# Gate products of an mLSTM layer in four column groups, values by token transposed, and rows of gate sums from scaled moving tiles

### Which function is being tuned?

```python
q_m = jnp.einsum('bshd,hde->bshe', hm(x_c), w_qk_m[0])
k_m = jnp.einsum('bshd,hde->bshe', hm(x_c), w_qk_m[1])
v_m = jnp.einsum('bshd,hde->bshe', hm(x_m), w_v_m)
qkv = jnp.concatenate([q_m.reshape(B, S, D_M), k_m.reshape(B, S, D_M), v_m.reshape(B, S, D_M)], axis=-1)
gates = (qkv @ w_if + b_if).astype(jnp.float32)          # 1536 x 8
i_pre, f_pre = jnp.split(gates, 2, axis=-1)
h = mlstm_chunkwise(f32(q_m), f32(k_m), f32(v_m), i_pre, jax.nn.log_sigmoid(f_pre))
...
b = jnp.cumsum(fc, axis=1).transpose(0, 2, 1)
Dm = jnp.where(tri, b[..., :, None] - b[..., None, :] + ic[..., None, :], -jnp.inf)
```

### What was edited?

Values by token are transposes of the finished values instead of products of their own. The gate products run after half a gate block; each head has 32 of the 128 columns of the array, with the weights of all four heads as its stationary tile, so that 8 of its 32 rows are wanted, and a product with a constant (`C_OWN`) adds up these rows while it transposes them. For the rows of gate sums VectorE multiplies the identity by the input gates and the triangle by the negated forget gates, adds them in halves, and TensorE multiplies the result by ones; only the first chunk's sum for the second chunk is still a product of its own.

```diff
+    for h in range(4):
+        c[40 * h:40 * h + 8, C_OWN:C_OWN + 8] = np.eye(8)
...
+        RULE, STEPS = U[:, 0:1024], U[:, 1024:2048]
...
             heads("mv", lambda h: wv[:, h, :], XM, lambda h: out("xm", l, h // 2))
+            heads("mq", lambda h: wqk[:, h, :], XC, lambda h: xc.at(l, h))
+            heads("mk", lambda h: wqk[:, 4 + h, :], XC, lambda h: xc.at(l, h))
+            t_gate(l, 3, (0,))
+            room = groups.take(T, "if", l)
+            for a, (name, src) in enumerate((("mv", VM), ("mq", QM), ("mk", KM))):
+                for h in range(4):
+                    T.wait_ge(*out(name, l, h // 2))
+                    k = 4 * ("mq", "mk", "mv").index(name)
+                    ins = t_mm(room[32 * h:32 * h + 32, 0:256], wif[:, k:k + 4, :], src[:, 256 * h:256 * h + 256],
+                               a == 0, a == 2)
+            ins.then_inc(*groups.fill("if", l))
             for t in range(2):
                 room = groups.take(T, "mvt", l, t)
                 for h in range(4):
-                    ins = t_mm(room[:, 128 * h:128 * h + 128], XM[:, 256 * h + 128 * t:256 * h + 128 * t + 128],
-                               wv[:, h, :], True, True)
+                    ins = T.q.transpose(room[:, 128 * h:128 * h + 128], VM[:, 256 * h + 128 * t:256 * h + 128 * t + 128],
+                                        ident)
                 ins.then_inc(*groups.fill("mvt", l, t))
-            heads("mq", lambda h: wqk[:, h, :], XC, lambda h: xc.at(l, h))
-            heads("mk", lambda h: wqk[:, 4 + h, :], XC, lambda h: xc.at(l, h))
-            room = groups.take(T, "if", l)
-            n = 0
-            for name, src in (("mv", VM), ("mq", QM), ("mk", KM)):
-                for h in range(4):
-                    T.wait_ge(*out(name, l, h // 2))
-                    w = wif[:, 4 * ("mq", "mk", "mv").index(name) + h, :]
-                    ins = t_mm(room[0:8, 0:256], w, src[:, 256 * h:256 * h + 256], n == 0, n == 11)
-                    n += 1
-            ins.then_inc(*groups.fill("if", l))
-            t_gate(l, 3)
+            t_gate(l, 3, (1,))
             room = groups.take(T, "ift", l)
             T.wait_ge(*out("if", l))
             for t in range(2):
-                ins = T.q.transpose(room[:, 8 * t:8 * t + 8], IFT[0:8, 128 * t:128 * t + 128], ident[0:8, 0:8])
+                ins = t_mm(room[:, 8 * t:8 * t + 8], IFT[:, 128 * t:128 * t + 128], CST[:, C_OWN:C_OWN + 8], True, True)
...
-            T.wait_ge(*forgets.at(l))
             for h2 in range(2):
                 room = groups.take(T, "rw", l, h2)
+                T.wait_ge(*ruled.at(l, h2))
+                t_mm(room[:, :], ones, RULE[:, 512 * h2:512 * h2 + 512], True, False)
                 for h in (2 * h2, 2 * h2 + 1):
-                    o = 256 * (h % 2)
-
-                    def col(v, t, c):
-                        return v[:, t, c:c + 1].to_broadcast([128, 128])
-                    t_mm(room[:, o:o + 128], col(IF, 0, h), ident, True, False)
-                    t_mm(room[:, o:o + 128], col(FNV, 0, h), tri, False, True)
-                    t_mm(room[:, o + 128:o + 256], col(IF, 1, h), ident, True, False)
-                    t_mm(room[:, o + 128:o + 256], col(FNV, 0, h), ones, False, False)
-                    ins = t_mm(room[:, o + 128:o + 256], col(FNV, 1, h), tri, False, True)
+                    o = 256 * (h % 2) + 128
+                    ins = t_mm(room[:, o:o + 128], FNV[:, 0, h:h + 1].to_broadcast([128, 128]), ones, False, h % 2 == 1)
...
# VectorE
-            v_copy(VT[:, 512:1024], ("mvt", l, 1), 512)
             v_copy(QM[:, 512:1024], ("mq", l, 1), 512, 0.5)
             v_copy(KM[:, 512:1024], ("mk", l, 1), 512, 0.5)
...
-            V.q.tensor_copy(IFT[0:8, :], groups.bank("if", l)[0:8, 0:256]).then_inc(*groups.empty("if", l))
+            V.q.tensor_copy(IFT, groups.bank("if", l)[:, 0:256]).then_inc(*groups.empty("if", l))
+            v_copy(VT[:, 512:1024], ("mvt", l, 1), 512)
             v_gate(l, 3)
...
+            V.q.tensor_tensor(rule, each(IF[:, :, 0:4]), every(ident), ALU.mult)
             V.wait_ge(*forget_exp.at(l, 1))
             V.q.scalar_tensor_tensor(FLV, fp, 0.0, lg, ALU.min, ALU.subtract).then_inc(*inputs.mark(l))
             V.wait_ge(*inputs.at(l))
             V.q.tensor_scalar(FNV, FLV, -1.0, None, ALU.mult).then_inc(*forgets.mark(l))
+            V.wait_ge(*forgets.at(l))
+            for h2 in range(2):
+                own = slice(2 * h2, 2 * h2 + 2)
+                V.q.tensor_tensor(steps[:, own], each(FNV)[:, own], every(tri)[:, own], ALU.mult).then_inc(*step.mark())
+                V.wait_ge(*step.now())
+                V.q.tensor_tensor(rule[:, own], rule[:, own], steps[:, own], ALU.add).then_inc(*ruled.mark(l, h2))
             v_gate(l, 4)
```

More of the change, by code:

```diff
@@ L99 @@
 C_CAUS = C_MA
-NCONST = 1384
+C_OWN = 1384
+NCONST = 1392
 def constants():
@@ L440, in program @@
             signal(n) for n in ("zed", "forget", "forget_exp", "decay", "inputs", "forgets"))
+        ruled = signal("ruled")
         guard_in, guard, weighed, quotient, ostat, oroot, onorm, turned = (
@@ L1366, in a_block_two @@
             a_copy(VM[:, 0:512], ("mv", l, 0), 512)
-            a_copy(VT[:, 0:512], ("mvt", l, 0), 512)
             a_copy(QM[:, 0:512], ("mq", l, 0), 512, 0.5)
             a_copy(KM[:, 0:512], ("mk", l, 0), 512, 0.5)
+            a_copy(VT[:, 0:512], ("mvt", l, 0), 512)
             a_hi(gate_slot(l, 5))
@@ L1941, in v_block_two, with each, every @@
             V.q.scalar_tensor_tensor(ab, fp, -1.0, fp, ALU.mult, ALU.max).then_inc(*forget.mark(l))
+            rule, steps = (v.rearrange("p (h t n) -> p h t n", h=4, t=2) for v in (RULE, STEPS))
+            def each(v):
+                return v.rearrange("p t h -> p h t")[:, :, :, None].to_broadcast([128, 4, 2, 128])
+            def every(v):
+                return v[:, None, None, :].to_broadcast([128, 4, 2, 128])
+            V.wait_ge(*full("if", l))
+            V.q.tensor_tensor(rule, each(IF[:, :, 0:4]), every(ident), ALU.mult)
             V.wait_ge(*forget_exp.at(l, 1))
```

### What did one profiled run look like?

One profiled execution on the slowest core, in us unless ns is written; L12 is line 12 of the kernel. 1 busy time (PEld: TensorE's weight loads), 2 busy tenths in 40 slices (PEclk: granted clock), 3 DMA queues, 4 the chain that ended last, 5 costly groups with the idle time before them and its releaser, 6 DMA issues.

```text
span 2317.9 us, 30751 instructions
## 1 busy us (share of the span) xinstructions
PE 2276.0 (98%) x12474; PEld 1953.8 (84%) x12474; DVE 1753.9 (76%) x2262; ACT 1371.7 (59%) x1793; POOL 75.0 (3%) x93
## 2 busy tenths in 40 slices
PE   8999999999999999999999999999999999999997
PEld 6898888898888999788899888888888888888885
DVE  6876556977454568655666899989999899989997
ACT  4654444654443454444354477777777777777774
POOL 3100001300000000000000000000000000000000
PEclk9999999999999999999999899999999999999998
DMA  7455554645554435555423589999999999999995
GB/s 251 174 189 187 181 203 148 201 164 191 189 180 159 161 128 200 185 196 182 146 106 139 216 337 380 366 357 358 367 366 368 353 364 368 368 349 364 379 357 193
DMA packets 82134, 583.48 MB, mean 252 GB/s; under 512 B 9488, under 2 KB 10816, under 8 KB 12480
## 3 DMA queue, kind: packets, MB, share of 16 engines
q1 hardware_dynamic: 80352, 568.87, 65.9%
q10 hardware_dynamic: 1632, 12.55, 1.9%
HBM read 580.32 MB, written 1.06 MB: 251 GB/s over the span
## 4 chain that ended last, share of the span: by engine, by line
PE 89%; DVE 7%; DMA 2%; ACT 1%; POOL 1%; issue 0%; ACTq 0%; SPq 0%; DVEq 0%
PE bank L459 27%; PE bank L461 27%; PE bank L460 27%; PE bank L456 5%; DVE wl L1486 3%; DMA raw<-in_ws 2%; PE bank L647 2%; PE bank L693 1%; POOL SM L2187 1%; DVE L L1736 1%; DVE X L1585 0%; DVE SM L1518 0%; DVE X L1530 0%; ACT wh L1085 0%; DVE BIAS L1823 0%
## 5 line engine op out<-in xcount | busy, mean ns | idle before, releaser
L1486 DVE TENSOR_TENSOR wl<-raw,wh 128x1024 fp32r<-128x1024 f32 x706 | 832.2, 1227 | 245.6 <-ACT wh L1085 243.3
L1085 ACT ACTIVATE wh<-raw 128x1024 fp32r<-128x1024 f32 x706 | 706.8, 1054 | 351.7 <-PE bank L461 302.0
L459 PE MATMUL bank<-wh,GH 128*128 128x512 f32 x896 | 352.0, 393 | 0.0
L461 PE MATMUL bank<-wh,GL 128*128 128x512 f32 x896 | 349.3, 390 | 0.0
L460 PE MATMUL bank<-wl,GH 128*128 128x512 f32 x896 | 348.9, 389 | 0.0
L1486 DVE TENSOR_TENSOR wl<-spare,wh 128x1024 fp32r<-128x1024 f32 x264 | 309.7, 1221 | 25.7 <-ACT wh L1085 24.9
L1085 ACT ACTIVATE wh<-spare 128x1024 fp32r<-128x1024 f32 x264 | 264.4, 1054 | 63.9 <-PE bank L461 63.8
L459 PE MATMUL bank<-wh,HH 128*128 128x512 f32 (+1 forms) x768 | 289.4, 377 | 10.3 <-DVE HL L1501 6.2
L461 PE MATMUL bank<-wh,HL 128*128 128x512 f32 (+1 forms) x768 | 287.1, 374 | 0.0
L460 PE MATMUL bank<-wl,HH 128*128 128x512 f32 (+1 forms) x768 | 287.0, 374 | 0.0
L459 PE MATMUL bank<-HH,wh 128*128 128x256 f32 x832 | 239.4, 288 | 1.8 <-DVE HL L2025 1.8
(11 more groups left out here) (248 smaller groups left out, 3394.6 us busy)
## 6 DMA issues: line engine op xcount, KB each, us to landing
raw<-in_ws SPq DMA_DIRECT2D x353, 1024.0 KB, 6.4
spare<-in_ws SPq DMA_DIRECT2D x132, 1024.0 KB, 6.8
more<-in_ws SPq DMA_DIRECT2D x48, 1024.0 KB, 4.8
REL<-in_relb ACTq DMA_DIRECT2D x4, 1508.2 KB, 15.2
once<-in_ws SPq DMA_DIRECT2D x4, 1024.0 KB, 9.9
LNB<-in_ln ACTq DMA_DIRECT2D x3, 1024.0 KB, 5.3
LNB<-in_ln ACTq DMA_DIRECT2D x4, 512.0 KB, 4.5
raw<-in_ws SPq DMA_DIRECT2D x2, 816.0 KB, 4.4
```

The source lines that it names most:

```text
L459: T.q.matmul(o, l[0], r[0], start=start, stop=False)
L461: return T.q.matmul(o, l[1], r[0], start=False, stop=stop)
L1085: A.q.activation(sets[c % NSET][0][:, half * i:half * i + half], raws[stream.place[n]][:, half * i:half * i + half], ACT.Copy).then_inc(*h ...
L1486: V.q.tensor_tensor(wl[:, half * i:half * i + half], raw[:, half * i:half * i + half], wh[:, half * i:half * i + half].bitcast(f32), ALU.s ...
```

### How long did it take before?

| what | before |
| --- | --- |
| median of 3 runs | 2319.77 us |
| the profiled execution's own time | 2319.24 us |
| its span | 2317.9 us |
| TensorE busy | 2276.0 us (98%), 12474 matmuls |
| VectorE busy | 1753.9 us (76%), 2262 instructions |
| ScalarE busy | 1371.7 us (59%), 1793 instructions |
| chain that ended last | TensorE 89%, VectorE 7%, DMA 2% |
| L456 (plain f32 products) in that chain | 5% |

### Did it help?

| | before | after |
| --- | --- | --- |
| median | 2319.59 us (20 runs, 2317.75 to 2321.36) | 2315.18 us (20 runs, 2313.91 to 2320.37) |
| span of the profiled execution | 2317.9 us | 2314.2 us |
| TensorE busy | 2276.0 us | 2269.8 us |
| VectorE busy | 1753.9 us | 1761.6 us |
| mLSTM stage, layer 2 | 49.72 us | 46.65 us |

What follows compares the result with a forecast made beforehand. TensorE was taken to set the end: its work falls by 6 us a layer, less 1.1 us of new wait on VectorE, net 4.9 a layer and 9.8 in both, giving 2310.0 us, range 2306.0 to 2315.0.

Steps and rivals of the forecast that it cites:

- The gate products, four heads side by side in quarters of the array: In the mLSTM layers' gate products, quarters overlap as halves do: 0.06 us a record, 1.5 us instead of 5.3, 3.8 saved.
- Values by token as transposes: On TensorE, values by token took 1.8 us; eight transposes at 0.11 to 0.12 us take 0.9, so 0.9 saved.
- one more change between f32 and fp32r and the longer transposing: On TensorE, an added switch of product type and longer transposing of the gate sums cost about 0.5 us.
- VectorE's margin of 1.4 us: Gates were negated 1.4 us before TensorE's need; earlier gate blocks remove this margin, putting 1.1 us of new wait on TensorE.
- Rows of gate sums in 2.7 us: On TensorE, four records of 512 columns and eight of 128 replace 40 records of 4.5 us: 1.8 saved.
- Later waits shift along: After the mLSTM stages, later waits move earlier with the saving: net 4.9 us a layer, 9.8 in both.

### Why was the prediction wrong?

Forecast: 2310.0 us, 4.9 us saved in each of two mLSTM layers, all of which was to reach the end. Measured: 2315.18 us; 3.07 and 3.38 us saved in the two stages, and not all of it at the end.

**Main cause.** The third part of the change, the rows of gate sums from tiles that VectorE prepares, was to take 2.7 us on TensorE instead of 4.5 behind a new wait of 1.1 us, 0.7 us net. In layer 3 TensorE was idle for 0.36 us before the gate sums and for 0.83 us before the rows. Its granted clock then fell from 1.00 to 0.50, from 2.4 to 1.2 GHz, and the rows took 4.37 us. From the end of the gate blocks to the end of the first scores TensorE needed 7.45 us in layer 3 (7.73 in layer 2) instead of 6.03: the part lost 1.4 us (1.7) where it was to gain 0.7. That idle time and the clock are the cause was shown by filling TensorE's idle time with products that nobody reads: the clock stayed at 1.00, the rows took 2.60 us, the stages were 1.25 and 1.35 us shorter, and the kernel needed 2312.29 us, 2.9 us less than without this extra work. With the rows formed as before and the two other parts of the change kept, the kernel took 2311.80 us, 3.4 us less than with all three, of which the two stages account for 1.55. The rows part alone, put into the kernel before, met no wait, took 2.69 us and shortened the stages by 1.85 and 1.86 us: the same part gains or loses by what the other two leave of its cover.

The Trainium skill's page "TensorE: Matmul & The Clock Gate", section "Part 1: The HAM clock gate", states that a gate sets TensorE's clock by how busy it has been recently, at one of two rates, 2.4 or 1.2 GHz. The trace agrees: the profile's granted clock goes from 1.00 to 0.50 here, and the fall comes right behind idle time.

The steps of the prediction one by one:

- *The gate products, four heads side by side in quarters of the array: 1.5 us, 3.8 saved.* Right: 1.48 us for the 24 records (two for every f32 product), from 0.222 us a record before. The Trainium skill's "TensorEngine Tiling (Array Packing)", section "Theoretical Speedup", gives up to 4 times for dimensions of 32 or less; measured here are 3.6 times.
- *Values by token as transposes: 0.9 saved.* Right: the eight transposes were followed by the next gate block 0.85 us after their start (1218.94 to 1219.79), against 1.8 us before.
- *About 0.5 us for one more change between f32 and fp32r and the longer transposing.* It did not show: up to the end of the second gate block layer 3 saved 4.8 us (26.45 us before, 21.66 after), not the 4.2 that 3.8, 0.9 and this 0.5 make.
- *VectorE's margin of 1.4 us is gone and TensorE waits 1.1 us.* Right in kind, and the chain shows each link that was named: landing, ScalarE, split, gates, products. It was too short: TensorE came to the gate sums 4.8 us earlier and not 4, and its two pauses, counted from start to start, cost 1.5 us in layer 3 (0.52 and 0.97) and 1.8 in layer 2 (0.83 and 0.97).
- *Rows of gate sums in 2.7 us, 1.8 saved.* This is the step that failed: they took 4.37 and 4.34 us, 0.2 saved. The price of a record was taken from rows at full clock, and then TensorE was made to wait right in front of them; a fall of the clock behind that wait stood nowhere in the sum.
- *Later waits shift along.* This failed too, with a smaller sum. In the two profiles the stages save 6.45 us and the spans differ by 3.7. Between the layers, 0.77 us that the profile after had gained ahead of layer 2's stage, where the change touches none of TensorE's work, and the 3.07 of layer 2 shrink to 2.1 at the start of layer 3's stage, and between the end of that stage and the end of the kernel another 1.8 us go.

The loss between the layers lies behind layer 2's layer norm, where TensorE idles in every kernel. After in that place (columns: window, length, busy share of TensorE, its weight loads, VectorE, ScalarE and GpSimd with counts, TensorE's granted clock, DMA share, GB/s):

```profile
934.00:935.00 1.00, 0.48 (x4) 0.24 (x3) 1.00 (x2) 0.94 (x2) 0.00 (x0) 1.00 0.00 0
935.00:936.00 1.00, 0.95 (x2) 0.81 (x3) 1.00 (x2) 0.12 (x1) 0.00 (x0) 0.54 0.00 0
...
938.00:939.00 1.00, 1.00 (x4) 0.77 (x4) 0.00 (x0) 0.00 (x0) 0.00 (x0) 0.75 0.97 410
```

and before, 4 us later and after the same idle times of 1.87 and 0.57 us:

```profile
938.00:939.00 1.00, 0.43 (x5) 0.22 (x3) 1.00 (x2) 0.91 (x2) 0.00 (x0) 1.00 0.00 0
939.00:940.00 1.00, 1.00 (x5) 0.83 (x6) 1.00 (x2) 0.00 (x0) 0.00 (x0) 1.00 0.00 0
```

The clock falls in the one and holds in the other, which costs after about 1.7 us. All five profiles of changed kernels have the fall, the one profile of before has not. Of the 1.8 us at the end 1.2 are a pause between two VectorE instructions of the final layer norm, in after's timeline:

```profile
2303.93 0.21 DVE L1520 BATCH_NORM_AGGREGATE SM<-SM 128x2 f32<-128x12 f32 x1 [1.23 <-issue]
```

It stands in three of the six profiles (after, with the idle time filled, and with the rows part alone) and waits for nothing that the profile shows. Why the clock holds or falls behind the layer norm, and what the pause is, stays open; no run tests them, and each is known from single profiles only. They are of the size by which the medians of most changed kernels fall short of their savings in the two stages (6.45 us against 4.4 for the whole change); that they are the reason is argued, not shown. One kernel does not fit: with the rows formed as before, the profile has the clock's fall behind the layer norm, yet the median is 7.9 us below before's, nearly the 8.0 that its stages save.

### What carries over to other kernels?

A cost taken from rows at full clock is safe only if the engine is busy up to that place: where a change puts waits in front of TensorE, count the waits and, as a case of its own, the work behind them at half speed, or put work ahead of the waits. In the mLSTM stages two pauses close together lowered the clock, and a single one of up to 1.12 us did not. A part that moves work from TensorE to another engine lives from the cover that stands ahead of it; price it after the other parts have taken theirs, and look for a part that is better left out. When a wait goes, follow the next engine: with the score products put ahead of the rows as cover, a new wait on ScalarE came some 10 us later.

### What did the runs show of the hardware?

- TensorE's granted clock fell to 0.50 after idle times of 0.36 and 0.83 us (layer 3) and of 0.67 and 0.83 us (layer 2) with six records of 4 columns between them. It held at 1.00 where only the wait ahead of those records was left (0.32 us idle in layer 3 and 0.74 in layer 2, with the rows formed as before) and behind a lone idle time of 1.12 us (with the scores put ahead of the rows).
- Idle time alone does not decide it: behind layer 2's layer norm TensorE was idle for 1.87 and 0.57 us both before and after the change, and the clock held in the one profile and fell to 0.50 in the other.
- F32 products with 32 columns of the array each, four heads side by side, ran 24 records of 256 columns in 1.48 us, 0.062 us apart, against 0.222 us for such a record one after another before.
- A 512-column f32 record took 0.43 us at full clock (0.86 us for two in the kernel with its idle time filled) and 0.85 us at half (1.71 us for two after the change, 1232.96 to 1234.67 us).
- A pause of 1.2 us in VectorE's program near the end appeared in three kernels of six and is not explained.
